# Retention on one core: the recurrent updates share a bank with the outputs, two steps later

## The diff under test

The U points move from 5 + 9c and 7 + 9c to 7 + 9c and 9 + 9c, and U goes from bank 7, where it alternated with W, to bank 6, where it alternates with O. The order of VectorE's read-outs moves with the points.

```diff
 RC_POINTS = [(2, "OI")] + [(4 + 9 * c, f"O{c}") for c in range(NT)] + \
-    [(5 + 9 * c, f"U{c}0") for c in range(NT)] + [(7 + 9 * c, f"U{c}1") for c in range(NT)] + \
+    [(7 + 9 * c, f"U{c}0") for c in range(NT)] + [(9 + 9 * c, f"U{c}1") for c in range(NT)] + \
     [(p, f"W{b}0") for b, p in enumerate(W_STEPS)] + [(p + 1, f"W{b}1") for b, p in enumerate(W_STEPS)]
...
 def r_bank(name):
-    return {"T": 5, "S": 6, "O": 6, "U": 7, "W": 7, "M": 5 + (name[-1] == "1")}[name[0]]
+    return {"T": 5, "S": 6, "O": 6, "U": 6, "W": 7, "M": 5 + (name[-1] == "1")}[name[0]]
```

## What the kernel has to compute

```python
def retention_chunk(state, q, k, v, log_g):
    ...
    scores = jnp.einsum('bthd,bshd->bhts', q, k) * decay[None]
    inner = jnp.einsum('bhts,bshe->bthe', scores, v)
    cross = jnp.einsum('bthd,bhde->bthe', q * q_decay[None, :, :, None], state)
    new_state = jnp.exp(t * log_g)[None, :, None, None] * state + jnp.einsum('bshd,bshe->bhde', k * k_decay[None, :, :, None], v)
    return new_state, inner + cross
def odd_layer_prompt(x, g_mix, w_in, w_out):
    q, k, v, g = split_ret(rmsnorm(x, g_mix) @ w_in, bsz, seq)
    state, o = lax.scan(step, state0, (to_chunks(q), to_chunks(k), to_chunks(v)))   # 4 chunks
    ...
def odd_layer_sample(x, state, g_mix, w_in, w_out):
    new_state, o = retention_chunk(state.astype(F32), q, k, v, retention_log_decay())   # 8 sequences
```

## Where the time went without the edit

| part | value |
| --- | --- |
| median of the timed runs | 3265.61 us |
| the profiled execution, its own time | 3263.39 us |
| its span | 3261.6 us |
| TensorE busy | 3178.3 us, 97% |
| VectorE busy | 1012.0 us, 31% |
| ScalarE busy | 994.8 us, 30% |
| TensorE's share of the chain that ended last | 91% |
| TensorE waiting for the fold of a W (L2506) | 14.0 us in 8 waits, the longest 1.8 us |

### Its profile

How to read it: one execution, slowest core, us unless ns; L and a number is a source line. 1 busy time by engine, 2 the same in 40 slices (tenths; PEclk the granted TensorE clock), 3 DMA queues, 4 the chain that set the end, 5 groups by cost and what they waited for, 6 DMA issues and landing times.

```text
span 3261.6 us, 41400 instructions
## 1 busy us (share of the span) xinstructions
PE 3178.3 (97%) x14963; PEld 2506.1 (77%) x14963; DVE 1012.0 (31%) x1771; ACT 994.8 (30%) x1515; POOL 1056.4 (32%) x444
## 2 busy tenths in 40 slices
PE   8999999999999999999999999999999999999997
PEld 6887777777887787777868777786877768878875
DVE  2202353332113423324142333414243351120336
ACT  6523343233233431222213122221313231122333
POOL 6632322232333133232323233232323323333321
PEclk9999999999999999999999999999999999999999
DMA  7433222223223343334344333434333462332232
GB/s 264 140 85 100 68 67 76 64 69 117 81 80 117 104 166 117 108 114 137 114 135 126 116 112 114 132 115 136 120 117 119 133 215 97 113 102 82 82 132 104
DMA packets 211007, 374.22 MB, mean 115 GB/s; under 512 B 20401, under 2 KB 59281, under 8 KB 207569
## 3 DMA queue, kind: packets, MB, share of 16 engines
q1 hardware_dynamic: 137744, 233.34, 23.1%
q10 hardware_dynamic: 73104, 138.57, 12.7%
HBM read 312.68 MB, written 60.16 MB: 114 GB/s over the span
## 4 chain that ended last, share of the span: by engine, by line
PE 91%; DVE 5%; ACT 1%; DMA 1%; issue 1%; DVEq 1%; ACTq 0%
PE bank L630 22%; PE bank L632 21%; PE bank L631 21%; PE bank L634 5%; PE bank L635 5%; PE bank L672 4%; PE bank L1211 2%; PE bank L1207 1%; PE bank L1173 1%; PE bank L1164 1%; PE bank L656 1%; PE bank L658 1%; PE bank L657 1%; PE bank L1203 1%; PE bank L867 1%
## 5 line engine op out<-in xcount | busy, mean ns | idle before, releaser
L607 POOL TENSOR_TENSOR w_lo<-w_raw,w_hi 128x1024 fp32r<-128x1024 f32 x440 | 1056.2, 2401 | 2165.7 <-ACT w_hi L1278 2165.2
L630 PE MATMUL bank<-w_hi,xT_hi 128*128 128x512 f32 (+1 forms) x2720 | 1110.4, 408 | 5.3 <-DVE xT_lo L2324 2.8
L632 PE MATMUL bank<-w_hi,xT_lo 128*128 128x512 f32 (+1 forms) x2720 | 1058.7, 389 | 0.0
L631 PE MATMUL bank<-w_lo,xT_hi 128*128 128x512 f32 (+1 forms) x2720 | 1055.6, 388 | 0.0
L1278 ACT ACTIVATE w_hi<-w_raw 128x1024 fp32r<-128x1024 f32 x440 | 466.2, 1060 | 1404.5 <-PE bank L635 1288.0
L630 PEld LDWEIGHTS bank<-w_hi,xT_hi 128*128 128x128 f32 x2720 | 512.5, 188 | 139.9 <-issue 40.9
L632 PEld LDWEIGHTS bank<-w_hi,xT_lo 128*128 128x128 f32 x2720 | 511.8, 188 | 109.2
L631 PEld LDWEIGHTS bank<-w_lo,xT_hi 128*128 128x128 f32 x2720 | 513.0, 189 | 107.4 <-issue 13.4
L634 PE MATMUL bank<-w_hi,xT_sample 128*128 128x512 f32 (+1 forms) x776 | 312.9, 404 | 2.0 <-DVE R L2048 1.6
L635 PE MATMUL bank<-w_lo,xT_sample 128*128 128x512 f32 (+1 forms) x776 | 300.7, 388 | 0.0
L1290 ACT ACTIVATE R<-bank 128x512 f32<-128x512 f32 (+5 forms) x230 | 114.9, 505 | 341.8 <-PE bank L672 270.1
(11 more groups left out here) (215 smaller groups left out, 2407.7 us busy)
## 6 DMA issues: line engine op xcount, KB each, us to landing
w_raw<-in_w_in_ret SPq DMA_DIRECT2D x128, 512.0 KB, 3.7
w_raw<-in_w_in_even SPq DMA_DIRECT2D x80, 512.0 KB, 3.7
w_raw<-in_w_in_ret SPq DMA_DIRECT2D x128, 256.0 KB, 2.9
R<-in_state_ret ACTq DMA_DIRECT2D x64, 512.0 KB, 5.4
out_ret_state_sample<-R ACTq DMA_DIRECT2D x64, 512.0 KB, 3.4
w_raw<-in_w_out_ret SPq DMA_DIRECT2D x64, 512.0 KB, 3.7
w_raw<-in_w_out_even SPq DMA_DIRECT2D x32, 512.0 KB, 3.7
mix_scratch<-R ACTq DMA_DIRECT2D x16, 576.0 KB, 3.4
```

Of the source, the lines that this page charges most:

```text
L607: pool.tensor_tensor(wlo[:, s], raw[:, s], whi[:, s].bitcast(F32), ALU.subtract).then_inc(lo_ready, 1)
L630: pe.matmul(acc, th[:, k, tok], hi[:, kk, 0:width], start=first, stop=False)
L631: pe.matmul(acc, th[:, k, tok], lo[:, kk, 0:width], start=False, stop=False)
L632: mm = pe.matmul(acc, tl[:, k, tok], hi[:, kk, 0:width], start=False, stop=last)
```

## Measured

The kernel now needs 0.66% more time.

The changed kernel takes 3287.44 us (3284.32 to 3288.49, 4 runs), against 3265.35 us for the kernel before in the same comparison: a ratio of 1.0066, 95% interval 1.0048 to 1.0083. It is 22 us slower.

A forecast was written before the change was run, and what follows sets the result against it. TensorE, 97% busy, was taken to set the pace. Per head 0.9 + 0.6 + 0.3 + 0.65 - 0.41 = about 2.0 us, over 8 heads 16 us, from 3265.6 to 3281 us, taken as 3280, range 3270 to 3288.

The forecast's parts named there:

- Slower, and by how much: Whole kernel: about 2.0 us per head, 16 us over 8 heads; chance of slower by over 0.2% 0.84.
- Separate banks remove neither long wait: TensorE's waits before W20 (0.41 us) and W51 (1.76 us) do not come from U sharing bank 7, so both stay.
- U01's copy and scaling ahead of W11's fold, so W20 0.9 us later: VectorE does U01's copy (0.69 us) and key scaling (0.35 us) before W11's fold; W20 starts about 0.9 us later.
- U21 ahead of W41, 0.6 us, all of it before W51: U21's fold delays W41, OI and W50 in turn; the wait before W51 grows by about 0.6 us.
- U10 behind ScalarE's copy of O1, 0.65 us: At step 16, U10, now in O1's bank, waits about 0.65 us for ScalarE to copy O1.
- W71 behind U31's fold and W70's, 0.3 us: U31, standing ahead of W70, costs W71 perhaps 0.3 us per head.
- The gain of 0.41 us per head from leaving bank 7: A 0.41 us gap before a U, probably U30 behind W61, may go: 3.3 us in all.
- The other side: TensorE's waits are mostly U and W alternating in one bank: about 3256 us; chance of faster by over 0.2% 0.06.

## Looking back

### Why the prediction was right

The cause first: the changed kernel is 22 us slower because the moved U matmuls (updates of the prompt's state) meet other read-outs: those of W (updates of the samples' states) and of O (the prompt's outputs). U01, U21 and U31 now stand on the steps of W11, W41 and W70, and VectorE, which takes its folds in a fixed order, folds U first; TensorE then waits for the bank of W. U10 also waits for ScalarE's copy of O1, whose bank it now shares. This is shown by a kernel that kept the new bank and moved U10 and U21, U30 and U31 by a single step each: it took 3271.57 us, against 3287.44 us with the change and 3264.89 us before.

- **Slower, and by how much.** Predicted was about 2.0 us per head, 16 us in all, 3280 us with 3270 to 3288; measured 3287.44 us, at the upper end. In the trace a head in which the clock does not fall takes 190.63 us in place of 188.3 us, 2.35 us more, 18.8 us over eight heads. The waits alone would give about 3284 us (an estimate, 3265.35 + 18.8), inside the range; what took it on to the upper end is most likely the clock, which the prediction left out.
- **Separate banks remove neither long wait.** Right. The waits before W20 and W51 were 0.41 and 2.18 us of idling on the weight loader before, and 1.49 and 2.38 us after. With U in the new bank at the new points, but its folds of U01, U21 and U31 put behind those of W, they were 0.42 and 2.18 us, as before: the separate bank took nothing off them. The second comes from VectorE reading out OI between two folds of W, which the change does not touch.
- **U01's copy and scaling ahead of W11's fold, so W20 0.9 us later.** Right, a little low: 1.49 - 0.41 = 1.08 us.
- **U21 ahead of W41, 0.6 us, all of it before W51.** The mechanism held, and it splits: 0.63 us of new idling before W50 and 0.20 us more before W51. Taking U21 one step earlier returned W50 to none and W51 to 2.18 us, and 0.6 us per head.
- **U10 behind ScalarE's copy of O1, 0.65 us.** The idle time is 0.77 us; moving U10 one step later took it away and gave 0.5 us per head.
- **W71 behind U31's fold and W70's, 0.3 us.** Low: the loader idles 0.56 us there, where it did not wait before.
- **The gain of 0.41 us per head from leaving bank 7.** The size was right and the place wrong: it was U00 behind W01, not U30 behind W61, that had waited in bank 7.
- **What was missing.** TensorE's clock. After the longer waits before W50 and W51 the granted clock fell to 0.50 for about 3 us in four heads of the trace, and such a head took 192.0 to 192.6 us in place of 190.6. The kernel before shows it in none at that place. The spans of the two profiled executions differ by 25.0 us: 18.8 us are the waits, and the lower clock adds 4.8 us in the three of its heads whose length could be taken. The 22 us of the timed runs cannot be split that way, since they have no timeline. With U21 alone one step earlier no head had the lower clock. With U10 alone one step later, which leaves both of those waits as long, four heads had it. What decides in which heads it falls is open: with the folds in another order and the wait before W51 as before, two heads still had it, two with U back in bank 7, and one with the four single steps, each in one trace.
- **The other side did not come.** The fear was that the alternation of U and W in bank 7 was what TensorE waited for, which would have made the kernel faster, 3256 us. Of that alternation only the 0.41 us before U00 was there to be gained. With the new points and U back in bank 7 the kernel took 3292.44 us, so the new bank is worth a few us beside the old one at these points, and the points lose more. No run gave U the new bank at its old points, so what the bank alone would do is not shown.

The idle times of the weight loader overstate a little what a head loses. The new ones sum to 1.08 + 0.63 + 0.20 + 0.77 + 0.56 - 0.42 = 2.82 us, and a head grew by 2.35 us. Ahead of W50 the loader idled 0.63 us and the matmul side 0.21 us, since part of the loader's idle time lies under a matmul that is still running. The length of a head is the safer measure.

One experiment missed, and shows why the room was tight. With the folds of U01, U21 and U31 put behind those of W, and TensorE's program unchanged, the waits for W20, W50, W51 and W71 went back to 0.42, 0, 2.18 and 0 us, and the time still was 3284.60 us: O1 then waited 2.02 us for U01's copy, in the bank that the change makes them share, and of which it also needs the result.

### What to carry to other kernels

When small matmuls go between the steps of a large one, count per step what the engine that reads them out has to do, in its own order: a pair of folds that meets on one step (0.7 to 0.8 us each, plus a 0.35 us scaling) is paid by the next matmul that needs the bank, even where that engine is busy 31% of the time. A second bank helps only where the wait was for the bank itself; before splitting, look which read-out ended last ahead of each wait. And when such a point must move, try the neighbouring steps one by one, since single steps of four points returned about 16 of the 22 us here.

### What the hardware showed that was not expected

VectorE's scaling of keys from SBUF to SBUF (128x256, float32) takes 0.35 us, but far longer where it starts while GpSimd's weight subtraction of 2.4 us is running. In the kernel before, 16 of the 64 scalings of W's keys start so and take 1.66 to 2.46 us; the other 48 take 0.35 us. With the folds in the other order it ran from 1472.64 to 1474.52, and GpSimd's instruction from 1471.97 to 1474.38; the kernel before shows the same pair in head 1:

```profile
1472.10 2.40 POOL L607 TENSOR_TENSOR w_lo<-w_raw,w_hi 128x1024 fp32r<-128x1024 f32 x1 [7.04 <-ACT w_hi L1278]
1472.78 1.87 DVE L2455 TENSOR_SCALAR ret_split<-R,cst 128x256 fp32r<-128x256 f32 x1
```

Each of the 16 ends 0.15 us behind GpSimd's instruction, and so it is in after. Folds that read PSUM kept their 0.75 us. The Trainium skill ("GPSIMD Engine Reference", section "1. Specifications") says that GpSimd shares its SBUF interfaces with VectorE and contends with some of its instructions; the rows fit that, but no run here took GpSimd's instruction away, so the shared interface as the cause is argued and not shown.
